# A Fourier mixing stage with a re-laid input and a folded channel transform, and input weights loaded by converting transfers

### Which function is being tuned?

```python
shift_l, scale_l, gate_l = jnp.split(jax.nn.silu(c) @ ada_w + ada_b, 3, axis=-1)
h_l = rms_norm(x, norm_w) * (1.0 + scale_l[:, None, :]) + shift_l[:, None, :]
pl = split_proj(h_l @ w_in)
...
def fourier_mix(v, w_f):
    vg = v.astype(jnp.float32).reshape(b_, L, FNET_GROUPS, FNET_GW)   # 4 groups of 64 channels
    f = jnp.fft.fft2(vg, axes=(1, 3), norm='ortho').real
    return (f.reshape(b_, L, BRANCH_W) @ w_f).astype(v.dtype)
```

### Which lines change?

- `Bv` becomes two halves of 128 channels, each [tokens, 128]. `proj` stores two transfers per group instead of one, in runs of 256 bytes.
- `mod_weights`: the buffers and the three conversions go. POOL issues eight transfers that read float32 `wp` and write bfloat16 `Wb`, after PE has used the fourth `ada_w` slab.
- `fnet`: the reorder into `X0p` goes; part 1 reads its stationary operand from `X0` in place, 128 columns that lie 256 bytes apart, and waits only for `D1` and `X0`, which are loaded first. `M3` has its own semaphore. Parts 3 and 5 become one: a product `CW` of the channel transform and `fwb` (four matmuls of 256 columns) is made once, and each tile is four matmul steps with `CW` moving and the token data `X3v` stationary. A latent tile's step is two matmuls of 64 stationary columns each, placed in the two column halves of the array (`tile_position`); the stationary columns lie 512 (layer 0) or 256 bytes (layer 1) apart.

```diff
-        self.Bv = scr("Bv", [NT, 256], BF16)
+        self.Bv = scr("Bv", [2, NT, 128], BF16)
...
-            for k in range(8):
-                q.wait_ge(cva, k - 1)
-                q.wait_ge(cvd, k - 1)
-                q.wait_ge(cvp, k - 1)
-                q.e.dma_start(out=stg[k % 2], in_=L['wp'][k * 128:(k + 1) * 128, :]).then_inc(*slot[k % 2].up(16))
...
-                q.e.activation(out=Wb[:, k, 0:1024], in_=stg[k % 2][:, 0:1024], func=AF.Copy).then_inc(*cva.up())
...
+        def pool(q):
+
+            q.wait_ge(akm, 4)
             for k in range(8):
-                q.e.tensor_copy(out=Wb[:, k, 1024:2048], in_=stg[k % 2][:, 1024:2048]).then_inc(*cvd.up())
...
+                q.e.dma_start(out=Wb[:, k, :], in_=L['wp'][k * 128:(k + 1) * 128, :]).then_inc(*wb_in.up(16))
+            q.wait_ge(wb_in, 128)
...
-                    q.e.dma_start(out=tm(self.Bv, t0, e), in_=sBV[b][:, 0:n4, :]).then_inc(*st0[b].up(16))
+                    for h in range(2):
+                        q.e.dma_start(out=tm(self.Bv[h], t0, e),
+                                      in_=sBV[b][:, 0:n4, h * 128:(h + 1) * 128]).then_inc(*st0[b].up(16))
...
+        X0 = c("fX0", [64, 2, 64, 128], BF16)
...
+                elif g < nb2:
+                    out, src = CW[:, g - nb1], ps.rearrange("p (z n) -> p z n", z=2)
...
-            q.e.activation(out=X0pv[:, 64:96], in_=X0v[:, 64:96], func=AF.Copy).then_inc(*cpa.up())
...
-            q.wait_ge(k_in, 96)
-            for g in range(32):
-                q.wait_ge(*((cpd, 1), (cpp, 1), (cpa, 1), (cpd, 2))[g // 8])
+            q.wait_ge(d1_in, 16)
+            q.wait_ge(x0_in, 32)
+            for g in range(nb1):
                 ps = bank(g)
                 for i in range(4):
-                    m = q.e.matmul(ps[:, i * 128:(i + 1) * 128], lhsT=X0p[:, g * 4 + i, :], rhs=D1, start=True, stop=True)
+                    m = q.e.matmul(ps[:, i * 128:(i + 1) * 128], lhsT=X0.rearrange("r t c q -> r (t c) q")[:, :, g * 4 + i],
+                                   rhs=D1, start=True, stop=True)
+                m.then_inc(*mm.up())
+            q.wait_ge(fwc, 1)
+            q.wait_ge(ch_in, 16)
+            for mc in range(2):
+                ps = bank(nb1 + mc)
+                for z in range(2):
+                    m = q.e.matmul(ps[:, z * 256:(z + 1) * 256], lhsT=CHc[:, z, :], rhs=fwb[:, mc, :], start=True, stop=True)
                 m.then_inc(*mm.up())
             q.wait_ge(eA, 16)
             q.wait_ge(eD, 16)
+            q.wait_ge(m3_in, 64)
...
-                for j in range(4):
-                    m = q.e.matmul(ps, lhsT=CH[:, mc * 4 + j, :], rhs=X3v[:, j // 2, j % 2, kb * k3:(kb + 1) * k3, :],
-                                   start=(j == 0), stop=(j == 3))
...
-                for mc in range(2):
-                    m = q.e.matmul(ps[:, 0:256], lhsT=RT[:, mc, ti * 128:(ti + 1) * 128], rhs=fwb[:, mc, :],
-                                   start=(mc == 0), stop=(mc == 1))
+                for j, (mc, z) in enumerate(((0, 0), (0, 1), (1, 0), (1, 1))):
+                    if ti < 2:
+                        m = q.e.matmul(ps[:, 0:256], lhsT=X3cv[:, mc, z, ti * 128:(ti + 1) * 128], rhs=CW[:, mc, z, :],
+                                       start=(j == 0), stop=(j == 3))
+                    else:
+                        for h in range(2):
+                            m = q.e.matmul(ps[h * 64:(h + 1) * 64, 0:256], lhsT=X3v[:, mc, z, (ti - 2) * 2 + h, :],
+                                           rhs=CW[:, mc, z, :], start=(j == 0), stop=(j == 3), tile_position=(0, h * 64))
```

More of the change, by code:

```diff
@@ L213, in mod_weights @@
         ada = [S('ada_in%d' % i) for i in range(4)]
-        slot = [S('w_in%d' % i) for i in range(2)]
+        wb_in = S('w_in')
         ra, rd, cols, mods = S('mod_row_act'), S('mod_row_dve'), S('mod_cols'), S('mod_done')
-        cva, cvd, cvp, akm = S('w_act'), S('w_dve'), S('w_pool'), S('ada_used')
+        akm = S('ada_used')
         def sp(q):
@@ L256, in act @@
                 q.e.activation(out=mrow[0:2, j * 512:(j + 1) * 512], in_=psR[j][0:2, :], func=AF.Copy).then_inc(*ra.up())
-            for k in range(8):
-                q.wait_ge(slot[k % 2], 16 * (k // 2 + 1))
-                q.e.activation(out=Wb[:, k, 0:1024], in_=stg[k % 2][:, 0:1024], func=AF.Copy).then_inc(*cva.up())
         def dve(q):
@@ L1272, in fnet @@
         t0 = 0 if need_ctx else 2
[L1274 to L1278, removed]
+        nb1 = 32
+        nb2 = nb1 + 2
+        nb3 = nb2 + 2 * (64 // k2)
+        nb = nb3 + 2 if need_ctx else nb3
+        x0_in, d1_in, m3_in, fw_in, c_in, g_in = S('fx_in'), S('fd_in'), S('fm_in'), S('fw_in'), S('fc_in'), S('gate_in')
+        ch_in, fwc = S('fch_in'), S('fw_cast')
         mm, eA, eD, fy, yst = S('f_mm'), S('f_evict_act'), S('f_evict_dve'), S('f_y'), S('y_store')
@@ L1303, in sp @@
         def sp(q):
-            bv = self.Bv[NC_:NT, :].rearrange("(r c) k -> r c k", c=64)
-            for x in range(4):
[L1306 to L1310, removed]
-            q.e.dma_start(out=fwf, in_=L['fw'].rearrange("(a p) n -> p a n", p=128)).then_inc(*fw_in.up(16))
+            q.e.dma_start(out=D1, in_=self.fD1_d).then_inc(*d1_in.up(16))
+            for t in range(2):
+                q.e.dma_start(out=X0[:, t], in_=self.Bv[t, NC_:NT, :].rearrange("(r c) k -> r c k", c=64)).then_inc(*x0_in.up(16))
+            q.e.dma_start(out=fwf, in_=L['fw'].rearrange("(a p) n -> p a n", p=128)).then_inc(*fw_in.up(16))
+            q.e.dma_start(out=CHc, in_=self.fCHc_d).then_inc(*ch_in.up(16))
+            for x in range(4):
+                q.e.dma_start(out=M3[:, x * 16:(x + 1) * 16], in_=self.fM3_d[l][:, x * 16:(x + 1) * 16]).then_inc(*m3_in.up(16))
             if need_ctx:
-                q.e.dma_start(out=Vc, in_=self.Bv[0:NC_, :].rearrange("(i p) k -> p i k", p=128)).then_inc(*c_in.up(16))
+                for t in range(2):
+                    q.e.dma_start(out=Vc[:, :, t * 128:(t + 1) * 128],
+                                  in_=self.Bv[t, 0:NC_, :].rearrange("(i p) k -> p i k", p=128)).then_inc(*c_in.up(16))
                 q.e.dma_start(out=DC, in_=self.fDC_d).then_inc(*c_in.up(16))
-                q.e.dma_start(out=CHc, in_=self.fCHc_d).then_inc(*c_in.up(16))
             for a, b in by4(t0, NQ):
@@ L1371, in pe @@
                                 m.then_inc(*mm.up())
-            q.wait_ge(eA, nb3 // 2)
-            q.wait_ge(eD, nb3 // 2)
-            for g in range(nb3, nb4):
-                ps = bank(g)
-                mc, kb = divmod(g - nb3, 64 // k3)
-                for j in range(4):
-                    m = q.e.matmul(ps, lhsT=CH[:, mc * 4 + j, :], rhs=X3v[:, j // 2, j % 2, kb * k3:(kb + 1) * k3, :],
-                                   start=(j == 0), stop=(j == 3))
-                m.then_inc(*mm.up())
             if need_ctx:
                 q.wait_ge(c_in, 48)
-                for g in (nb4, nb4 + 1):
+                for g in (nb3, nb3 + 1):
                     ps = bank(g)
                     for i in range(2):
-                        m = q.e.matmul(ps, lhsT=Vc[:, i, (g - nb4) * 128:(g - nb4 + 1) * 128], rhs=DC[:, i, :],
+                        m = q.e.matmul(ps, lhsT=Vc[:, i, (g - nb3) * 128:(g - nb3 + 1) * 128], rhs=DC[:, i, :],
                                        start=(i == 0), stop=(i == 1))
                     m.then_inc(*mm.up())
-                q.wait_ge(eA, nb4 // 2 + 1)
-                q.wait_ge(eD, nb4 // 2 + 1)
-                for g in (nb4 + 2, nb4 + 3):
-                    ps = bank(g)
-                    for z in range(2):
-                        m = q.e.matmul(ps[:, 0:256], lhsT=CHc[:, z, :], rhs=X3cv[:, g - nb4 - 2, z, :],
-                                       start=(z == 0), stop=(z == 1))
-                    m.then_inc(*mm.up())
-            q.wait_ge(fwc, 1)
             q.wait_ge(eA, nb // 2)
@@ L1626, in fnet_consts @@
     C, S = np.cos(ph), np.sin(ph)
-    CH = np.zeros((128, 2, 2, 2, 2, 64))
-    for chp in range(128):
-        g, jj = chp // 32, chp % 32
-        for ch2 in range(2):
-            CH[chp, g // 2, ch2, 0, g % 2, :] = C[2 * jj + ch2]
-            CH[chp, g // 2, ch2, 1, g % 2, :] = S[2 * jj + ch2]
-    CH = CH.reshape(128, 8, 128)
     t = np.arange(256, dtype=np.float64)
```

45 lines of the change are left out of this document (11 added, 34 removed).

### What does the profiler show before the change?

One profiled execution on the slowest core, in us unless ns is written; L12 is line 12 of the kernel. 1 busy time (PEld: TensorE's weight loads), 2 busy tenths in 40 slices (PEclk: granted clock), 3 DMA queues, 4 the chain that ended last, 5 costly groups with the idle time before them and its releaser, 6 DMA issues. The chain is left out here.

```text
span 2201.5 us, 42767 instructions; the slowest of 8 cores (2173.1 to 2201.5 us)
## 1 busy us (share of the span) xinstructions
PE 1598.3 (73%) x13198; PEld 889.4 (40%) x13198; DVE 1167.1 (53%) x3447; ACT 1259.5 (57%) x2549; POOL 432.5 (20%) x494
## 2 busy tenths in 40 slices
PE   7089999999295967841839968099997668472648
PEld 1044544544153645521624431055554435251524
DVE  0136767776453758994852320147776135585633
ACT  0266767675396979654702210377777778664612
POOL 0203444444400011001031100214455100200101
PEclk9589999999597985555769988599998888655569
DMA  8623334331527133006048967622334233402168
GB/s 289 213 81 93 100 100 110 101 101 60 157 74 222 31 79 101 2 27 184 5 131 277 307 243 263 229 65 90 111 129 131 87 115 132 136 2 73 53 194 284
DMA packets 147029, 285.03 MB, mean 129 GB/s; under 512 B 24724, under 2 KB 95624, under 8 KB 141240
## 3 DMA queue, kind: packets, MB, share of 16 engines
q1 hardware_dynamic: 126552, 211.08, 31.3%
q0 software_dynamic: 20256, 71.22, 10.0%
HBM read 197.94 MB, written 84.31 MB: 128 GB/s over the span
## 5 line engine op out<-in xcount | busy, mean ns | idle before, releaser
L466 PE MATMUL psb<-Wb_m,hT_p 128*128 128x512 bf16 (+2 forms) x2752 | 600.4, 378 | 9.9 <-ACT sA_p L415 9.4
L466 PEld LDWEIGHTS psb<-Wb_m,hT_p 128*128 128x128 bf16 x2752 | 272.8, 99 | 315.0 <-issue 27.9
L400 ACT ACTIVATE hT_p<-psb,modT,Amod 128x128 bf16<-128x128 f32 x544 | 194.2, 447 | 0.0
L1490 PE MATMUL psb<-Wo_o,yT_o 128*128 128x512 bf16 x800 | 185.9, 387 | 0.0
L452 PE MATMUL psb<-ident_f_sb,xn_p 128*128 128x128 f32 x544 | 81.3, 294 | 125.7 <-ACT xn_p L392 101.5
L1460 ACT ACTIVATE yT_o<-psb 128x1024 bf16<-128x1024 bf16 x50 | 51.2, 1024 | 206.8 <-PE psb L1475 206.8
L877 ACT ACTIVATE dPT_d<-psb 128x1024 bf16<-128x1024 f32 (+1 forms) x196 | 158.7, 899 | 7.5 <-PE psb L844 6.9
L1510 DVE TENSOR_TENSOR xo_o<-psb,oxt_o 128x512 f32<-128x512 f32 x100 | 69.1, 691 | 151.1 <-PE psb L1490 151.1
L573 POOL TENSOR_TENSOR cqk_p<-nrm_p,wc_p 128x384 f32<-128x384 f32 x54 | 61.9, 1146 | 315.3 <-DVE nrm_p L528 299.9
L748 ACT ACTIVATE cPT_c<-psb 128x512 bf16<-128x512 f32 (+1 forms) x143 | 112.7, 956 | 9.3 <-PE psb L719 9.2
L452 PEld LDWEIGHTS psb<-ident_f_sb,xn_p 128*128 128x128 f32 x544 | 63.8, 150 | 131.1 <-issue 130.0
(11 more groups left out here) (180 smaller groups left out, 3251.4 us busy)
## 6 DMA issues: line engine op xcount, KB each, us to landing
stgW_m<-wp SPq DMA_DIRECT2D x16, 1552.0 KB, 8.9
adaw_m<-ada_w SPq DMA_DIRECT2D x16, 1536.0 KB, 10.7
xt_p<-xin SPq DMA_DIRECT2D x34, 512.0 KB, 3.8
oxt_o<-xin SPq DMA_DIRECT2D x34, 512.0 KB, 6.5
X<-xo_o POOLq DMA_DIRECT2D x34, 512.0 KB, 7.1
xt_p<-X SPq DMA_DIRECT2D x34, 512.0 KB, 3.7
yt_o<-Ymix SPq DMA_DIRECT2D x50, 256.0 KB, 7.2
Gs<-sG_p POOLq DMA_DIRECT2D x12, 1024.0 KB, 5.8
```

Source lines behind the costliest of these rows:

```text
L400: a = q.e.activation(out=hT[i % 3][:, kc, :], in_=TP[half][:, kk * 128:(kk + 1) * 128], func=AF.Identity, scale=Am[:, kc, mi:mi + 1], bias ...
L466: m = q.e.matmul(MM[g % 4][:, 0:c1 - c0], lhsT=hT[i % 3][:, kc, :], rhs=Wb[:, kc, c0:c1], start=(kc == 0), stop=(kc == 7))
L1490: m = q.e.matmul(MM[g % 6], lhsT=yT[i % 3][:, k, :], rhs=w[:, k, h * 512:(h + 1) * 512], start=(k == 0), stop=(k == 7))
```

### How fast was the old version?

| | us |
|---|---|
| runs | 2225.11 median of 3 (2197.78 to 2278.79) |
| profiled execution, its own time | 2202.99 |
| its span on the slowest core | 2201.5 (the eight cores: 2173.1 to 2201.5) |
| mod_weights, layer 0 and 1 | 0 to 98, 1314 to 1409 |
| fnet, layer 0 and 1 | 1015 to 1120, 2023 to 2101 |
| PE busy over the span | 1598.3 (73%) |

### Faster or slower?

Faster: a run takes 2.7% less time than it did.

The changed kernel took 2143.47 us (median of 4 runs, 2138.61 to 2153.66), the kernel before 2211.45 beside it; the ratio is 0.9725, with a 95% interval of 0.9678 to 0.9771. The profiled run took 2143.56 us, its span is 2142.0 on core 1, so the profiled executions differ by 59.4 us where the prediction said 73.

The account below looks back on a forecast made before the run. Bound: in mod_weights a weight stream that pauses in the middle, in fnet PE's waits for CH and POOL's copy. Terms -27 - 30 - 17 + 1 = -73 from 2203.0 gave 2130 us; forecast 2115 to 2145, range 2105 to 2190.

Parts of the forecast that it names:

- mod_weights, -27: mod_weights, both layers: weights stream from about 34.6 us at the plain rate, ending 11 and 16 us earlier.
- Rivals 1 and 5: mod_weights: converting transfers at 208 GB/s, 2180 us, chance 0.18; or conversion itself limits them, under 200 GB/s, slower kernel, 0.10.
- The sign named for them: mod_weights profile: 200 GB/s or less between 40 and 80 us would show slow transfers, 300 or more the forecast.
- fnet layer 0, -30: fnet of layer 0: load, part 1, CW, part 2, context, merged part and tail sum to 75.0 us against 105.1.
- rival 4: fnet's early start isn't reached, X0 landing with M3 at 24.3 us: 2146 us, chance 0.06.
- the strided stationary operand: fnet: strided loads pass every 0.123 us, as in part 2; part 1 15.7 us, warm merged tile 0.49 us.
- The merged part: fnet's last part: layer 0 7 slow tiles in 6.0 us, then 27 at 0.49, 19.3 us; layer 1 10.4.
- fnet layer 1, -17: fnet of layer 1: the same kinds of terms sum to 61.1 us against 78.0.
- Rival 2: fnet: strided loads exposed without a partner, part 1 at 0.265 us, tiles 1.06: 2191 us, chance 0.04.
- Rival 3: fnet's merged part: column halves run one after the other, 0.87 us a warm tile for 0.49: 2155 us, chance 0.05.
- Bv stores, +1: proj: 19 more POOL issues of 0.75 us; only layer 1's last group lengthens the stage, +1 us.
- proj is set by PE: proj: PE sets the stage's length, so the additional Bv store issues cost only +1 us, not +14.

Follow-up runs that it names:

- e3: Changed kernel with the converting transfers waiting for the eighth use of ada_w instead of the fourth; ratio to the kernel before 0.9818.
- e4: Kernel before with four stgW buffers instead of two, conversions still on ACT, DVE and POOL; ratio 0.9973 (0.9928 to 1.0018).
- e12: e6 with 4 bytes of padding per row of X1 and X3, so stationary columns lie 260 or 516 bytes apart; ratio to the kernel before 0.9551.
- e5: Changed kernel with fnet's stationary operands from other addresses, output wrong, layer 1's merged steps without column halves; one run, fnet 69.3 and 58.6 us.
- e9: Changed kernel with X1 and X3 stored in blocks of 32 elements, stationary columns 64 bytes apart; ratio to the kernel before 0.9607.
- e6: Changed kernel with six xt buffers in proj instead of three; ratio to the kernel before 0.9652.
- e1: Kernel before with only mod_weights changed, weights by converting transfers; ratio 0.9918.
- e11: Changed kernel with part 1's stationary columns 128 (layer 0) or 192 bytes (layer 1) apart, output wrong; one run, part 1 13.87 and 13.84 us.

### Why was the prediction right, and where it was wrong?

The forecast of 2130 us against 2143.5 is made of the right mechanisms in the stages that the change rewrites; its own terms, -73, came out at -70, and 10.8 us came from a stage that it held to be nearly untouched. That the terms come so near is partly luck: `mod_weights` gained 2.8 us more than forecast, `fnet` 5.9 less.

- **mod_weights, -27; measured -29.8.** Start 34.6, measured 35.4; next stage at 87, measured 85.2; layer 1 77.8 us. The 25.3 MB of both matrices moved, from the first issue to the last landing (84.2 us; the 1.5 for landing and barrier was 1.0), in 81.7 us, 310 GB/s, and in layer 1 in 76.8 us, 329: the plain rates of the earlier trace rows. Rivals 1 and 5 (208 GB/s and less) are out. The sign named for them, 200 GB/s or less in the column from 40 to 80 us, did appear, and it was a wrong sign (busy PE, PEld, DVE, ACT, POOL; last columns PEclk, DMA share, GB/s):

```profile
3.00:34.50 31.50, 22.41 (x48) 4.28 (x49) 0.00 (x0) 1.50 (x2) 0.00 (x0) 1.00 0.97 303
34.50:54.50 20.00, 17.68 (x41) 3.38 (x40) 0.00 (x0) 0.00 (x0) 4.39 (x8) 0.98 1.02 239
54.50:84.00 29.50, 6.66 (x33) 2.29 (x31) 2.43 (x6) 1.54 (x3) 0.00 (x0) 0.62 0.95 158
```

  The three stretches add up to 19.0 MB, that is 12.6 of `ada_w` and 6.4 for `wp`: the column counts the bfloat16 bytes written, half of the float32 read, so 158 stands for about 316 GB/s read. e3 and e4 show that the reason given, the pause in the earlier trace rows, was the right one.
- **fnet layer 0, -30; measured -26.6.** The load took 13.8 us (13.6), which ends rival 4. Part 1 took 16.9 (15.7), `CW` 2.1 (1.7), part 2 18.6 (20.1), the context 2.8 (1.6, without the wait for its own eviction), the merged part 21.6 (19.3), the tail 2.7 (3.0). **The term that was mis-sized is the strided stationary operand**: 0.123 us was the pace of part 2 per row half, where the loads of two halves take turns; on one half alone part 1 came to 0.132 (0.140 in the mean of the cores), and a merged step to 0.148. That the missing partner makes this difference is argued, not shown. That part 2 was itself held by the addresses I did not see: with others it takes 10.6 us (e12). And the evictions, which I held to be untouched, went from 0.69 to 1.09 us in part 1.
- **The merged part** was wrong twice, in opposite directions. The clock was low for about 4 us, not 6, so fewer tiles were slow; the warm tile took 0.592 us (27 tiles in 15.99), not 0.49. The windows of the tiles of layer 0 (busy PE, PEld, DVE, ACT, POOL, then PEclk):

```profile
1068.65:1072.00 3.35, 3.35 (x39) 3.35 (x40) 1.76 (x5) 0.00 (x0) 0.00 (x0) 0.69 0.00 0
1072.00:1088.40 16.40, 16.40 (x222) 16.22 (x220) 11.85 (x28) 0.00 (x0) 0.00 (x0) 1.00 0.38 113
```

  0.69 is a mix of 1.2 and 2.4 GHz, then 2.4 is granted to the end; PE is busy throughout. Loads cover nearly all of that time (16.22 of 16.40), but they do so in e5 as well (9.87 of 10.00 us at 2.4 GHz), where a tile takes 0.44 us; that the addresses of the loads set the pace is shown by e5 alone.
- **fnet layer 1, -17; measured -14.5**, by the same terms: part 1 16.9, merged 11.0 (10.4).
- **Rival 2** (exposed loads, 0.265 us each) was half right on the mechanism and far off in size: part 1 at 0.132, tiles at 0.592 instead of 1.06. The merged part's loads, of 64 columns each, last 110 ns with contiguous columns (e5), 197 at 64 bytes (e9) and 253 at 512 (after):

```profile
L1384 PEld LDWEIGHTS psb<-fCW_b,fX_b x256: 106/110/110, 1065.0 to 1078.8; 128*64 128x64 bf16 x128
```

```profile
L1377 PEld LDWEIGHTS psb<-fCW_b,fX_b x256: 184/197/223, 1047.7 to 1062.4; 128*64 128x64 bf16 x128
```

```profile
L1378 PEld LDWEIGHTS psb<-fCW_b,fX_b x256: 219/253/263, 1068.7 to 1088.0; 128*64 128x64 bf16 x128
```

  The tiles take 0.44, 0.47 and 0.59 us. The Trainium skill, "SBUF — State Buffer", in its section on the DMA port swizzle, gives 8 bf16 elements as the distance that can be strided for free. The trace agrees in so far as a load with columns 64 bytes apart is longer than a contiguous one; but most of the time is lost only at 256 and 512 bytes, and the measurement decides. In e5 the column halves kept 0.111 us a step, with loads of 110 ns. The Trainium skill, "TensorEngine Tiling", under restrictions, says that column tiling switches off the fast weight load. No cost of that is seen here, at 256 moving columns. Rival 3 (halves in turn) is out with the same number.
- **Bv stores, +1; measured about +1**, but at the end of `proj` in layer 0 (8.3 to 9.2 us on core 1); in layer 1, where the prediction had it, the end is not longer (7.0 and 6.7). But **the step "proj is set by PE" failed**: PE waits there for ACT, and ACT for x. Shown: the wait sets the length (e6, 48 records), and the halved stores are not its cause (e1). Not shown: why it is longer in kernels without the old `mod_weights`. With three buffers their `proj` 0 has means of 483 to 495 us in eight executions, against 479.3 and 481.6 with the old stage. The pause itself is not the condition: e3 has one, and 484.4; and in layer 1, where the pause went as well, `proj` takes 353.3 us before and after. In the eight executions the cores enter `proj` 0 within 1.2 to 3.4 us of each other, each counted from its own first instruction, and within 4.5 to 6.5 in the kernels with the two old buffers; `proj` of layer 1 they enter over 32 us before and 26 after. That stores of eight cores fall together when the cores are in step, and hold up the loads, would fit; no run tested it.

The prediction also worked on the slowest core alone. In the mean of the cores the four stages gained 64.6 us, not 71.0: core 1 had the longest `mod_weights` before and the shortest part 1 of `fnet` after. Some side readings are off: the best ends are about -36 and -22 for `fnet` by its own terms, not -32 and -24 (with them the sum does give 2115), rival 2 counts 43 warm tiles where the forecast has 27 + 9, and the earlier trace rows shows loads at one distance only.

### What carries over to other kernels?

Before making a stage's work cheaper, look for the pause in its transfer stream; more buffers or an earlier issue may give the same gain. Keep the distance between columns of a strided stationary operand off 256 and 512 bytes: 4 bytes of padding per row were worth 23 us here (e6 to e12, both layers of `fnet`). Where only the slowest core counts, read each stage on all cores, since a wait for prefetched data can vary by 20 us and swallow part of a gain elsewhere.

### What did the runs show of the hardware?

- Stationary columns 256 bytes apart: loads of 256 ns for 128 columns, evictions of DVE 1.09 us apart (after); 64, 128, 192 and 260 bytes: 160 to 168 ns and evictions of 0.68 to 0.69 us (e5, e9, e11, e12). Other engines pay for PE's addresses: a cast on POOL took 2.89 us beside columns 256 bytes apart and 0.61 beside contiguous ones (e5).
- Transfers that convert float32 to bfloat16 while they move ran, together with the plain ones ahead of them, at 310 and 329 GB/s of float32 over the stage, where plain ones ran at 301 to 328.
- Six load buffers instead of three halved ACT's waits for x and didn't end them; what holds the loads up is open.
